# Where the squares stand beside a table load, and who adds them up in the pre-norms

### What does this kernel compute?

```python
def rms_norm(x, w):
    y = xf * lax.rsqrt(jnp.mean(xf * xf, axis=-1, keepdims=True) + RMS_EPS)
    return (y * w.astype(jnp.float32)).astype(x.dtype)

shift, scale, gate = jnp.split((c @ mod_w[layer, 0] + mod_b[layer, 0])[:, None, :], 3, axis=-1)
h = rms_norm(x, norm_w[layer, 0, 0]) * (1.0 + scale) + shift
y = mixer_ab(h, ...)                      # or mixer_cd, or swiglu(h, w_in, w_out)
x = x + gate * rms_norm(y, norm_w[layer, 0, 1])
```

### Which lines change?

Three edits. The table load of f0 and f1 moves from ahead of the squares of y to behind them (in f2, which has no norm of y, it stays where it was). The silu of the second c moves from the end of f0 into its tile 17. And in the pre-norms A1 to A4, blocks 2 and 3 are paired: `PAIRS` lists (norm, block) and replaces `PAIRED`; VectorE adds them at the end of `norm_b`, ahead of the low part of the next weight unit. Blocks 0 and 1 of these norms and all of A5 stay as they were.

```diff
-        PAIRED = [0, 1, 3, 5, 7, 10]
         NORMS = ["A0", "B0", "A1", "B1", "A2", "B2", "A3", "B3", "A4", "A5", "A6"]
+        PAIRS = [(NORMS.index(name), b) for name in NORMS
+                 for b in {"A1": (2, 3), "A2": (2, 3), "A3": (2, 3), "A4": (2, 3), "A5": ()}.get(name, range(4))]
...
             def norm_b(i, phase):
                 n = NORMS.index(f"B{i}")
                 squares(n, lambda b: wait_y(act, phase, b), lambda b: bank[Y_BANK.get(phase, 0) + b][:, :])
+                if phase in ("f0", "f1"):
+                    nc.scalar.preload_act_table_set("natural_log_exp_and_others")
                 norm_rstd(n)
...
                 for t in range(16, FT):
                     step(t)
+                    if phase == "f0" and t == 17:
+                        act.wait_ge(c_landed, 32)
+                        nc.scalar.activation(crow[:, 1, :], crow[:, 1, :], ACT.Silu).then_inc(csil_ready, 1)
                 hi.at = base + 3 * FT + 4
                 if phase != "f2":
                     shift_high(a)
                     split_upto(base + 3 * FT + 5)
-                if phase == "f0":
-                    act.wait_ge(c_landed, 32)
-                    nc.scalar.activation(crow[:, 1, :], crow[:, 1, :], ACT.Silu).then_inc(csil_ready, 1)
-                nc.scalar.preload_act_table_set("natural_log_exp_and_others")
                 if norm is not None:
                     norm_b(norm, phase)
+                else:
+                    nc.scalar.preload_act_table_set("natural_log_exp_and_others")
...
                     raw_low(a, 2 * b)
                     raw_low(a, 2 * b + 1)
+                for b in (2, 3):
+                    add_pair(NORMS.index(f"A{a}"), b)
                 split_upto(base + RING)
...
                 buf = squares_buffer(n, b)
-                if n in PAIRED:
-                    pe.wait_ge(pair_ready, 4 * PAIRED.index(n) + b + 1)
+                if (n, b) in PAIRS:
+                    pe.wait_ge(pair_ready, PAIRS.index((n, b)) + 1)
                     mm(bank[6][:, 0:S], ones, buf[:, 0:S], start=(b == 0), stop=(b == 3),
                        skip_group_check=True).then_inc(sq_used, 1)
                     return
```

### What did one profiled run look like?

The page is one execution under the profiler, slowest core; times in us unless marked ns, Lnnn a source line. Parts: engine busy times, 40 slices in busy tenths (PEclk is TensorE's granted clock), DMA queues, the critical chain, the costliest instruction groups (busy, mean ns, idle before and its releaser), DMA issues. The chain is left out here.

```text
span 1016.6 us, 19939 instructions
## 1 busy us (share of the span) xinstructions
PE 967.5 (95%) x7814; PEld 925.4 (91%) x7814; DVE 799.1 (79%) x1436; ACT 557.8 (55%) x1130; POOL 4.8 (0%) x15
## 2 busy tenths in 40 slices
PE   8968989999999999998999999999989899999996
PEld 6757869999999989988999999999888899999995
DVE  4738997798888777888789888877877757877775
ACT  3515874554444465574545444446567457776663
POOL 0100000000000000000000000000000000000000
PEclk9979999999999999999999999999999999999999
DMA  9995776498988756822479888874722436665531
GB/s 345 358 276 178 252 254 249 176 344 321 336 294 295 260 187 219 304 80 99 172 261 330 303 306 302 288 240 183 244 80 73 166 108 185 197 193 186 181 111 42
DMA packets 63004, 228.11 MB, mean 224 GB/s; under 512 B 7091, under 2 KB 7475, under 8 KB 62806
## 3 DMA queue, kind: packets, MB, share of 16 engines
q1 hardware_dynamic: 62150, 224.55, 64.3%
q0 software_dynamic: 640, 2.10, 0.8%
q10 hardware_dynamic: 144, 0.52, 0.1%
HBM read 225.57 MB, written 1.57 MB: 223 GB/s over the span
## 5 line engine op out<-in xcount | busy, mean ns | idle before, releaser
L1935 PE MATMUL bank<-hH,wH 128*128 128x258 f32 (+1 forms) x1520 | 438.0, 288 | 6.7 <-DVE hL L1313 2.6
L1936 PE MATMUL bank<-hL,wH 128*128 128x258 f32 (+1 forms) x1520 | 431.9, 284 | 0.0
L1937 PE MATMUL bank<-hH,wL 128*128 128x258 f32 (+1 forms) x1520 | 430.3, 283 | 0.0
L1266 DVE TENSOR_TENSOR wL<-raw,wH 128x1024 fp32r<-128x1024 f32 x264 | 320.9, 1220 | 43.6 <-ACT wH L780 42.1
L1935 PEld LDWEIGHTS bank<-hH,wH 128*128 128x128 f32 x1520 | 288.8, 190 | 13.0 <-issue 6.2
L780 ACT ACTIVATE wH<-raw 128x1024 fp32r<-128x1024 f32 x264 | 270.2, 1047 | 43.8 <-DMA raw<-in_weights 22.6
L1937 PEld LDWEIGHTS bank<-hH,wL 128*128 128x128 f32 x1520 | 289.9, 191 | 0.0
L1936 PEld LDWEIGHTS bank<-hL,wH 128*128 128x128 f32 x1520 | 289.5, 190 | 0.4
L1935 PE MATMUL bank<-aH,wH 128*128 128x256 f32 x592 | 168.1, 284 | 1.3 <-DVE aL L1499 1.3
L1937 PE MATMUL bank<-aH,wL 128*128 128x256 f32 x592 | 167.6, 283 | 0.0
L1936 PE MATMUL bank<-aL,wH 128*128 128x256 f32 x592 | 167.6, 283 | 0.0
(11 more groups left out here) (335 smaller groups left out, 1038.2 us busy)
## 6 DMA issues: line engine op xcount, KB each, us to landing
raw<-in_weights SPq DMA_DIRECT2D x264, 512.0 KB, 4.6
modbuf<-in_mods SPq DMA_DIRECT2D x129, 512.0 KB, 6.4
raw<-in_mods SPq DMA_DIRECT2D x10, 512.0 KB, 11.8
strips<-bias_table POOLq DMA_DIRECT2D x8, 256.0 KB, 13.5
strips<-in_mods SPq DMA_DIRECT2D x3, 512.0 KB, 15.5
modbuf<-in_weights SPq DMA_DIRECT2D x3, 512.0 KB, 14.0
x<-in_xT SPq DMA_DIRECT2D x2, 512.0 KB, 6.7
proj<-in_mods SPq DMA_DIRECT2D x2, 512.0 KB, 15.0
```

The costliest lines, as they stand in the source:

```text
L1266: V.tensor_tensor(wL[:, slot, :], raw[:, slot, :], wH[:, slot, :].bitcast(F32), ALU.subtract).then_inc(lo_ready[c], 1)
L1935: mm(out, lhs_h, rhs_h, start=start, stop=False, skip_group_check=True)
L1936: mm(out, lhs_h, rhs_l, start=False, stop=False, skip_group_check=True)
L1937: return mm(out, lhs_l, rhs_h, start=False, stop=stop, skip_group_check=True)
```

### What were the times without the change?

| | us |
|---|---|
| median of 3 runs | 1017.39 |
| the runs | 1015.71 to 1018.53 |
| the profiled execution | 1018.37 |
| its span in the trace | 1016.6 |
| TensorE (PE) busy | 967.5, 95% |
| VectorE (DVE) busy | 799.1, 79% |
| ScalarE (ACT) busy | 557.8, 55% |

### What was predicted before the run?

TensorE, busy without a gap in feed-forwards f0 and f1, was taken as the bound. 3.44 + 1.77 + 0.81 = 6.02 us off the median 1017.39 gives 1011.4; forecast 1010.0 to 1012.8, full range 1009.7 to 1014.2.

### Did it help?

Change in run time: -0.71%.

The changed kernel takes 1010.02 us (median of 4 runs, 1007.49 to 1014.82) against 1017.39 us. The ratio is 0.9929, 95% interval [0.9901, 0.9957], so between 4.4 and 10.1 us less; forecast were 6.0 us less and 1011.4 us. Measured again beside its halves it took 1012.19 us (median of 6) against 1018.41 (18), ratio 0.9936 [0.9917, 0.9955].

A forecast was written before the change was run, and what follows sets the result against it.

The forecast's parts named there:

- Part 1: Pre-norms A1 to A4: pairing blocks 2 and 3 takes eight products of 0.43 us off TensorE's path, 3.44 us.
- Part 2: End of f0: silu and table load no longer precede the squares, so Ln starts 1.77 us earlier.
- The margin of the load: End of f0: the table load behind the squares is through 0.15 us before Ln's inputs are ready.
- the first rival: Ends of f0 and f1: a pause between square and load makes Ln wait for the table; time 1013.6, 6 in 100.
- Part 3: End of f1: the table load moved behind the squares, no silu there; Ln 0.81 us earlier.
- Part 4: Tile 17 of f0: the silu's 1.04 us hide in ScalarE's wait of 3.40 us; cost 0.
- the steps: Whole kernel: each stretch from one norm's Ln to the next, its length less that in the kernel before; negative means shorter.
- a delay of 0.9 us: A1: the weight unit's low part up to 0.9 us later if VectorE's gap failed; would still cost nothing.
- a low stretch of the clock: Any stage: a drop of TensorE's granted clock that was not there before would show the forecast wrong; no size given.

The follow-up runs named there:

- its halves: Against the kernel before: only the additions of blocks 2 and 3, 1013.98 us (ratio 0.9959); only the table loads and silu moved, 1016.13 us (ratio 0.9972).
- load_twice: Changed kernel with a second, unneeded table load ahead of the needed one in B1 and B3; Ln-to-Ln stretches -0.61 and +0.35 us against the kernel before.
- pairs_late: Changed kernel with the two additions behind the next weight unit's low part in A1 to A4; Ln-to-Ln stretches there +0.06 to +0.08 us against the kernel before.
- pairs_all: Changed kernel with blocks 0 and 1 of A1 to A4 paired too, in VectorE's loop; Ln-to-Ln stretches there -0.76 to -0.80 us against the kernel before.

### Why was the prediction right?

- Part 1, eight products of 0.43 us on the path: measured 3.44 to 3.46 us over the four norms. Both additions were done 1.1 us before TensorE asked for the first; I had 0.9. They overlap (0.75 us for two of 0.42), so VectorE kept 0.31 us of its gap, not 0.13.
- Part 2, Ln as far behind TensorE's last product as in B0: 2.11 us measured, 2.09 taken from B0; gain 1.74 against 1.77. That the sums and not the squares are the bound then is seen in the rows: four products with ones without a wait, and Ln 0.03 us behind the last. `load_twice` shows the other side: with one more load, Ln follows the load.
- The margin of the load, 0.15 us by the forecast, was 0.18 in B1 and in B3. It is what kept the first rival away, and it is small; that there is no pause between square and load was read off rows before, not guessed.
- Part 3: 0.78 against 0.81.
- Part 4, silu hidden in tile 17: ScalarE's wait there shrank from 3.40 to 2.46 us and TensorE stayed busy without a gap, while the silu out of the end of f0 is worth 0.95 us by itself and 0.38 on top of the load (1.74 - 1.36).
- The sum: 6.02 forecast, 5.96 and 5.97 by the steps. The first measurement's 7.4 us is above that and the second's 6.2 near it; both intervals hold 6.0. So the mechanism is right by the steps, but that the first median, 1010.02, lies just inside the forecast's 1010.0 to 1012.8 is partly luck: no step accounts for the 1.4 us beyond 6.0. Whether anything beyond the steps was gained can't be told at this scatter and stays open.
- The choice of VectorE's order: the low part of the weight unit was not delayed at all in A1, so whether a delay of 0.9 us would cost nothing was not tried; `pairs_late` shows the other half, that delaying the additions instead costs all.
- What I had not counted with: one of the forecast's own signs of being wrong, a low stretch of the clock that was not there before, did appear. The profiled execution of the changed kernel has a loss of 3.6 us in sb. It is missing in the second trace of the changed kernel and present in the second of the kernel before, so the change doesn't bring it about. A reader with only that trace would have put the span, 1013.0 against the expected 1010.6, on the change.

### What carries over to other kernels?

Look for a place of the same program where the wait in question doesn't occur (B0 here), and read the gain off it; that came out within 0.03 us twice. Then ask in what order the helper engine gives out its results: two additions of 0.4 us in front of a weight unit were worth 0.86 us, behind it nothing. And work taken off the busiest engine pays in full only where that engine isn't waiting anyway; in `pairs_all`, where it follows another's pace, two products fewer per norm gained nothing.

### What did the runs show of the hardware?

A stretch at the lower clock level comes or doesn't at one and the same place of the program. Busy us by stretches of 2 us (columns as in the earlier trace rows) of the changed kernel in stage sb:

```profile
766.00:768.00 2.00, 0.91 (x6) 0.67 (x7) 2.00 (x4) 1.70 (x7) 0.00 (x0) 1.00 0.00 0
768.00:770.00 2.00, 2.00 (x12) 1.16 (x10) 0.04 (x1) 1.54 (x2) 0.00 (x0) 0.65 0.00 0
770.00:772.00 2.00, 2.00 (x11) 1.86 (x9) 1.63 (x5) 0.78 (x3) 0.00 (x0) 0.50 0.00 0
772.00:774.00 2.00, 2.00 (x11) 2.00 (x11) 1.12 (x1) 1.52 (x6) 0.00 (x0) 0.50 0.02 4
774.00:776.00 2.00, 2.00 (x13) 1.67 (x11) 1.30 (x2) 0.44 (x1) 0.00 (x0) 0.65 0.80 252
```

And of the kernel before in its second trace, 7 us later in the span:

```profile
773.00:775.00 2.00, 0.86 (x6) 0.54 (x6) 1.97 (x5) 1.83 (x8) 0.00 (x0) 1.00 0.00 0
775.00:777.00 2.00, 2.00 (x12) 1.33 (x12) 0.17 (x1) 1.43 (x2) 0.00 (x0) 0.67 0.00 0
777.00:779.00 2.00, 2.00 (x10) 1.69 (x9) 1.46 (x4) 0.72 (x4) 0.00 (x0) 0.50 0.00 0
779.00:781.00 2.00, 2.00 (x12) 2.00 (x12) 1.29 (x2) 1.69 (x7) 0.00 (x0) 0.50 0.01 4
781.00:783.00 2.00, 2.00 (x11) 1.67 (x11) 1.13 (x2) 0.30 (x1) 0.00 (x0) 0.62 0.63 238
```

Both times TensorE was busy less than half of 2 us (0.91 and 0.86), then the granted clock went to 0.50, the level of 1.2 GHz, and back over four such stretches. That is 2 x (0.35 + 0.50 + 0.50 + 0.35) = 3.4 us of clock in the first case. The stretch to A5 came out 3.6 and 3.7 us longer; the remaining 0.2 to 0.3 us had been lost by Ln of line 1205 (1201 before), at 756.0 in the first case, behind a shorter low stretch (granted clock 0.94 over 748 to 752 us and 0.63 over 752 to 756).

The little work ahead of the fall doesn't decide it. In the second trace of the changed kernel TensorE was just as idle at the same place, and the clock stayed at 1.00:

```profile
764.50:766.50 2.00, 0.87 (x7) 0.52 (x6) 1.96 (x5) 1.85 (x8) 0.00 (x0) 1.00 0.00 0
766.50:768.50 2.00, 2.00 (x16) 1.46 (x17) 0.47 (x2) 1.40 (x2) 0.00 (x0) 1.00 0.00 0
```

The first trace of the kernel before has 0.87 at this place too (771.5 to 773.5) and stays at 1.00. What decides between the two no run here shows; the same program does either. Differences between single traces of a few us are therefore worth nothing until such stretches are taken out; the steps of the forecast, on undisturbed stretches, agreed to 0.03 us between the two traces of the changed kernel.
